# Order of tile sizes in a decoder block kernel: first full tile of 384 tokens and last one of 288, in place of 288 first and 384 last

### What does this kernel compute?

```python
h = concatenate([meta, x], axis=1)                      # 16 meta tokens + 8192
u = rms_norm(h, norm_mix_g)
q, k, v, r, a_lr, c_in, g_gla, g_conf = split(u @ w_in)
log_a = log_sigmoid(a_lr @ w_alpha_up + b_alpha) / 16
o = gla_chunked(q, k, v, log_a)                         # S_t = diag(a_t) S_{t-1} + k_t^T v_t ; o_t = q_t S_t
br_gla = (rms_norm(o) * silu(r)) @ w_gla_o
c = causal_dwconv(c1 * sigmoid(c2), conf_dw_w)          # 31 taps
br_conf = silu(layer_norm(c)) @ w_conf_o
h = h + (sigmoid(g_gla) * br_gla + sigmoid(g_conf) * br_conf) @ w_out
u = rms_norm(h, norm_ffn_g)
a, bv = split(u @ w_up)                                 # 2 x 2816 channels
h = h + (silu(causal_dwconv(a, ffn_dw_w)) * bv) @ w_down   # 3 taps
return rms_norm(h)[:, 16:]
```

### Which lines change?

The order of the tile sizes is turned: ten tiles of 384 and then one of 288, in blocks of 128, 128 and 32. All tiles now run the FFN for all their tokens, so in the first tile the 32 warm-up tokens go through it too and are left out only by the store; the FFN is computed for 4128 tokens in place of 4096. The first tile has four windows of the long convolution in place of three, and the last has three in place of four. Loads and stores of the first and last tile are split to match.

```diff
--- before.py
+++ after.py
@@ -50,7 +50,7 @@
 def full_tiles():
     tiles, r = [], 0
     while r < FULL_TOKENS:
-        size = LEAD + 256 if r == 0 else TTM
+        size = min(TTM, FULL_TOKENS - r)
         tiles.append((r, size))
         r += size
     return tiles
@@ -229,15 +229,7 @@
 
     def blocks(n):
 
-        if n == NP:
-            return [(0, LEAD), (LEAD, 128), (LEAD + 128, 128)]
-        return [(i * 128, 128) for i in range(tokens(n) // 128)]
-
-    def ffn_blocks(n):
-        return [1, 2] if n == NP else [0, 1, 2]
-
-    def ffn_tokens(n):
-        return 256 if n == NP else TTM
+        return [(i, min(128, tokens(n) - i)) for i in range(0, tokens(n), 128)]
 
     def windows(n):
         return -(-tokens(n) // HOP)
@@ -299,7 +291,7 @@
         cmask = sb("cmask_s", [128, 512], BF16)
         walr = sb("walr", [128, 128], BF16)
         wau = sb("wau", [16, 512], BF16)
-        rmask = sb("rmask", [128, 3, TTM], BF16)
+        rmask = sb("rmask", [128, 2, TTM], BF16)
         half = sb("half", [128, 12], F32)
         ssum = {w: sb("ss_" + w, [128, 12], F32) for w in "uhyo"}
         smid = {w: sb("sm_" + w, [128, 12], F32) for w in "uhyoc"}
@@ -684,7 +676,7 @@
             tensor_transposes(pe, 'h', n, HN, lambda b: hn_l.at((n, b)))
             if n + 1 < NT:
                 tensor_v(pe, n + 1, 1)
-            F = ffn_tokens(n)
+            F = tokens(n)
             for i11 in range(11):
                 i, w = weights(pe, n, ('up', i11))
                 for jc in range(2):
@@ -697,7 +689,7 @@
                     tensor_columns(pe, ('ua', n, m), w, jc, U2, 0, F + 2, wait_of)
                     tensor_columns(pe, ('ub', n, m), w, 2 + jc, U2, 2, F + 2)
                 release[i] = ('ub', n, m)
-            fb = [(b, j * 128, 128) for j, b in enumerate(ffn_blocks(n))]
+            fb = all_blocks(n)
             for g in range(2):
                 tensor_rows(pe, n, [('dn', g, j) for j in range(3)], lambda b: ('dn', n, g, b), fb, act_chunk,
                             lambda kc: ps.drained(('ub', n, kc)))
@@ -874,8 +866,7 @@
                                scale=0.5)._wait_ge(*ps.filled(key)).then_inc(*ps.drain(key))
 
         def scalar_rows_squared(act, n, what, line_, when):
-            bs = ffn_blocks(n) if what == 'y' else range(3)
-            for j, b in enumerate(bs):
+            for b in range(3):
                 size = blocks(n)[b][1]
                 act.wait_ge(*when(b))
                 act.activation(out=rs[0:size, b, :] if what == 'y' else HN[0:size, b, :],
@@ -976,15 +967,15 @@
             return sq_x.at((n + 1, b - 1)) if b else sq_o.at((n, 2, 3))
 
         def scalar_final_squares(act, n):
-            for b in ffn_blocks(n):
+            for b in range(3):
                 act.wait_ge(*ps.drained(('dn', n, 1, b)))
-                act.wait_ge(*(sq_y.at((n, b - 1)) if b > ffn_blocks(n)[0] else sq_h.at((n, 2))))
+                act.wait_ge(*(sq_y.at((n, b - 1)) if b else sq_h.at((n, 2))))
                 act.activation(out=junk[:, :], in_=H[n % 2][:, b, :], func=AF.Square,
                                accum_out=ssum['y'][:, b:b + 1]).then_inc(*sq_y.inc((n, b)))
 
         def u2_span(n):
 
-            return (LEAD - 2, LEAD + 256, 0) if n == NP else (0, TTM, 2)
+            return 0, tokens(n), 2
 
         def scalar_u2(act, n, j):
             key = ('Th', n, j)
@@ -1032,7 +1023,7 @@
                 dve.wait_ge(*enb_l.at((NP, 3)))
             elif n:
                 dve.wait_ge(*ex_k.at((n - 1, 3)))
-            mask = rmask[:, 0 if n < NP else 1 if n == NP else 2, 0:TT]
+            mask = rmask[:, 0 if n < NP else 1, 0:TT]
             dve.tensor_tensor_scan(a_B[:, h % 2, 0:TT], mask, a_e[:, h % 3, 0:TT], 0.0, ALU.mult,
                                    ALU.add)._wait_ge(*ex_l.at((n, h))).then_inc(*scan_l.inc((n, h)))
             if n < NP:
@@ -1072,9 +1063,8 @@
             dve.memset(YU[:, :], 0.0)
             dve.memset(rmask[:, :, :], 1.0).then_inc(*setup_v.inc('ones'))
             dve.wait_ge(*setup_v.at('ones'))
-            for j, offs in ((1, (0, LEAD, LEAD + 128)), (2, (0, 128, 256))):
-                for o in offs:
-                    dve.memset(rmask[:, j, o:o + 1], 0.0)
+            for o in (0, 128, 256):
+                dve.memset(rmask[:, 1, o:o + 1], 0.0)
             dve.wait_ge(*consts.at('all'))
             dve.tensor_scalar(negb[:, :], vec[:, V_BA:V_BA + 4], -1.0, None, ALU.mult).then_inc(*setup_v.inc(0))
             vector_u(dve, 0)
@@ -1112,15 +1102,15 @@
 
         def vector_down(dve, n):
             for g in range(2):
-                for b in ffn_blocks(n):
+                for b, (off, size) in enumerate(blocks(n)):
                     key = ('dn', n, g, b)
-                    h = H[n % 2][:, b, g * 512:(g + 1) * 512]
+                    h = H[n % 2][0:size, b, g * 512:(g + 1) * 512]
                     dve.wait_ge(*hn_l.at((n, b)))
-                    dve.tensor_tensor(h, psb[ps.bank(key)][:, 0:512], h,
+                    dve.tensor_tensor(h, psb[ps.bank(key)][0:size, 0:512], h,
                                       ALU.add)._wait_ge(*ps.filled(key)).then_inc(*ps.drain(key))
 
         def vector_final(dve, n):
-            for b in ffn_blocks(n):
+            for b in range(3):
                 h = H[n % 2][:, b, :]
                 dve.wait_ge(*r_set.at(('y', n)))
                 dve.scalar_tensor_tensor(h, h, rstd['y'][:, b:b + 1], fgb[:, :], ALU.mult, ALU.mult)._wait_ge(
@@ -1450,12 +1440,11 @@
             pool_final(pool, NT - 1)
 
         def pool_final(pool, n):
-            bs = ffn_blocks(n)
-            for b in bs:
+            for b in range(3):
                 pool.wait_ge(*sq_y.at((n, b)))
             if n > NP:
                 pool.wait_ge(*ys_l.at((n - 1, 2)))
-            pool_rstd(pool, 'y', ('y', n), bs[0], len(bs), RMS_EPS, D)
+            pool_rstd(pool, 'y', ('y', n), 0, 3, RMS_EPS, D)
 
 
         def load_x(sp, n):
@@ -1470,10 +1459,11 @@
                     sp.wait_ge(*xn_pre.at((n - 2, b)))
             elif n > NP + 1:
                 sp.wait_ge(*y_out[n % 2].at(n - 2))
-            if n == NP:
-                sp.dma_start(out=H[n % 2][0:LEAD, 0, :], in_=src[r0:r0 + LEAD, :]).then_inc(*x_in[n % 2].inc((n, 0)))
-                src_ap = src[r0 + LEAD:r0 + tokens(n), :].rearrange("(b p) d -> p b d", p=128)
-                sp.dma_start(out=H[n % 2][:, 1:3, :], in_=src_ap).then_inc(*x_in[n % 2].inc(n))
+            if n == NT - 1:
+                src_ap = src[r0:r0 + 256, :].rearrange("(b p) d -> p b d", p=128)
+                sp.dma_start(out=H[n % 2][:, 0:2, :], in_=src_ap).then_inc(*x_in[n % 2].inc((n, 0)))
+                sp.dma_start(out=H[n % 2][0:tokens(n) - 256, 2, :],
+                             in_=src[r0 + 256:r0 + tokens(n), :]).then_inc(*x_in[n % 2].inc(n))
             else:
                 nb = len(blocks(n))
                 src_ap = src[r0:r0 + tokens(n), :].rearrange("(b p) d -> p b d", p=128)
@@ -1521,12 +1511,22 @@
             sp.dma_start(out=win[0:HALO, 0, :], in_=ct[size - HALO:size, 2, :]).then_inc(*tail_in.inc(n))
 
         def store_y(sp, n):
-            for b in ffn_blocks(n):
+            for b in range(3):
                 sp.wait_ge(*ys_l.at((n, b)))
-            r0 = full[n - NP][0] - LEAD if n > NP else 0
-            src = H[n % 2][:, ffn_blocks(n)[0]:3, :]
-            sp.dma_start(out=y[r0:r0 + ffn_tokens(n), :].rearrange("(b p) d -> p b d", p=128),
-                         in_=src).then_inc(*y_out[n % 2].inc(n))
+            r0 = full[n - NP][0] - LEAD
+            line_ = y_out[n % 2]
+            if n == NP:
+                sp.dma_start(out=y[0:128 - LEAD, :], in_=H[n % 2][LEAD:128, 0, :]).then_inc(*line_.inc((n, 0)))
+                sp.dma_start(out=y[r0 + 128:r0 + TTM, :].rearrange("(b p) d -> p b d", p=128),
+                             in_=H[n % 2][:, 1:3, :]).then_inc(*line_.inc(n))
+            elif n == NT - 1:
+                sp.dma_start(out=y[r0:r0 + 256, :].rearrange("(b p) d -> p b d", p=128),
+                             in_=H[n % 2][:, 0:2, :]).then_inc(*line_.inc((n, 0)))
+                sp.dma_start(out=y[r0 + 256:r0 + tokens(n), :],
+                             in_=H[n % 2][0:tokens(n) - 256, 2, :]).then_inc(*line_.inc(n))
+            else:
+                sp.dma_start(out=y[r0:r0 + TTM, :].rearrange("(b p) d -> p b d", p=128),
+                             in_=H[n % 2][:, :, :]).then_inc(*line_.inc(n))
 
         def sync_program(sp):
             load_x(sp, 0)
```

### Where does the old version spend its time?

The page is one execution under the profiler, slowest core; times in us unless marked ns, Lnnn a source line. Parts: engine busy times, 40 slices in busy tenths (PEclk is TensorE's granted clock), DMA queues, the critical chain, the costliest instruction groups (busy, mean ns, idle before and its releaser), DMA issues.

```text
span 2867.8 us, 41801 instructions; the slowest of 8 cores (2850.5 to 2867.8 us)
## 1 busy us (share of the span) xinstructions
PE 2531.9 (88%) x14822; PEld 1392.8 (49%) x14822; DVE 1340.8 (47%) x2371; ACT 1112.8 (39%) x2291; POOL 316.7 (11%) x459
## 2 busy tenths in 40 slices
PE   1777874799998998998999999999999999899888
PEld 1433443555545545554554554554554554555554
DVE  1655440444535535446445455454453553543544
ACT  2655432415514524424523532531541541452322
POOL 2221111102001101100100200200200200110010
PEclk9988987899999999999999999999999999999999
DMA  9999979883564555555456456356356456555443
GB/s 176 149 152 170 152 182 143 207 287 137 191 215 167 184 198 191 177 199 204 162 199 213 156 197 235 139 195 232 133 192 228 148 191 211 177 178 203 164 161 146
DMA packets 117120, 526.12 MB, mean 183 GB/s; under 512 B 8895, under 2 KB 46702, under 8 KB 67513
## 3 DMA queue, kind: packets, MB, share of 16 engines
q1 hardware_dynamic: 72562, 474.43, 48.1%
q0 software_dynamic: 38576, 38.59, 12.5%
q10 hardware_dynamic: 5783, 10.42, 1.1%
HBM read 534.18 MB, written 55.05 MB: 205 GB/s over the span
## 4 chain that ended last, share of the span: by engine, by line
PE 64%; DMA 18%; ACT 6%; DVE 5%; POOL 3%; issue 3%; ACTq 1%; another core or an unknown queue 0%; DVEq 0%; SPq 0%; POOLq 0%
PE ps L164 62%; DMA wsc<-weights 12%; DMA win<-ct 5%; ACT junk L170 3%; PE ps L167 2%; ACT SC L170 2%; POOL XN L179 1%; ACT a_e L170 1%; DVE H L188 1%; DMA fgb<-final_norm_g 1%; DVE Z L182 1%; DVE HN L179 1%; DVE HN L188 1%; POOL sr_o L182 1%; ACTq L200 1%
## 5 line engine op out<-in xcount | busy, mean ns | idle before, releaser
L164 PE MATMUL ps<-YU,slot 128*128 128x384 bf16 (+3 forms) x3872 | 619.5, 321 | 0.0
L164 PEld LDWEIGHTS ps<-YU,slot 128*128 128x128 bf16 x3872 | 376.6, 97 | 242.2 <-issue 0.5
L164 PE MATMUL ps<-slot,U 128*128 128x512 bf16 (+1 forms) x2112 | 474.1, 384 | 0.8 <-ACT win L170 0.8
L164 PE MATMUL ps<-U,slot 128*128 128x384 bf16 (+1 forms) x2272 | 394.0, 334 | 42.5 <-DVE HN L188 37.6
L188 DVE SCALAR_TENSOR_TENSOR a_e<-ps,vec,a_e 128x384 f32<-128x384 f32 (+1 forms) x484 | 293.3, 606 | 268.8 <-ACT a_e L170 260.3
L164 PE MATMUL ps<-slot,shared 128*128 128x512 bf16 (+1 forms) x1552 | 342.2, 380 | 2.1 <-POOL shared L182 2.1
L164 PEld LDWEIGHTS ps<-slot,U 128*128 128x128 bf16 (+1 forms) x2112 | 207.7, 99 | 258.7 <-issue 22.9
L164 PEld LDWEIGHTS ps<-U,slot 128*128 128x128 bf16 x2272 | 227.2, 101 | 201.4 <-issue 69.5
L170 ACT ACTIVATE a_e<-ps,vec 128x384 f32<-128x384 f32 (+1 forms) x242 | 160.3, 662 | 342.0 <-PE ps L164 340.9
L170 ACT ACTIVATE junk<-H 128x1024 bf16<-128x1024 f32 x130 | 137.3, 1056 | 394.7 <-DVE H L182 272.5
L164 PEld LDWEIGHTS ps<-slot,shared 128*128 128x128 bf16 (+1 forms) x1552 | 151.0, 98 | 186.6 <-issue 8.7
(11 more groups left out here) (141 smaller groups left out, 2670.3 us busy)
## 6 DMA issues: line engine op xcount, KB each, us to landing
slot<-wsc SPq DMA_DIRECT2D x386, 1024.0 KB, 4.9
wsc<-weights POOLq DMA_DIRECT2D x35, 1024.0 KB, 37.1
slot<-wsc SPq DMA_DIRECT2D x22, 768.0 KB, 4.2
H<-xp SPq DMA_DIRECT2D x10, 1536.0 KB, 18.5
H<-xf SPq DMA_DIRECT2D x10, 1536.0 KB, 10.3
y<-H SPq DMA_DIRECT2D x10, 1536.0 KB, 12.0
win<-ct ACTq DMA_DIRECT2D x10, 240.0 KB, 17.3
win<-ct ACTq DMA_DIRECT2D x10, 196.0 KB
```

Source lines behind the costliest of these rows:

```text
L164: return Step(self, self.engine and self.engine.matmul(*a, **k))
```

### How long did it take before?

| | us |
|---|---|
| median of 3 runs | 2868.64 (2864.85 to 3220.84) |
| profiled execution, its own time | 2869.32 |
| its span, slowest core | 2867.8 |
| TensorE busy (PE) | 2531.9 (88%) |
| VectorE, ScalarE, GpSimd busy | 1340.8, 1112.8, 316.7 |
| PE busy of 50 us: 400 to 450, 450 to 500 | 27.95, 22.59 |
| granted clock there | 0.77, 0.71 |
| PE busy of 225 us: 700 to 925 (one middle tile) | 213.56, clock 0.98 |
| PE busy of 78 us: 2790 to 2868 (end) | 64.93, clock 0.93 |

### Did it help?

Run time stayed within half a per cent, up by 0.33%.

The changed kernel takes 2879.16 us in the median (2872.89 at the lowest of 11 runs), the kernel before 2870.89 us (2862.61 at the lowest of 11). The ratio is 1.0033, with a 95% interval of 1.002 to 1.0045: about 9.5 us slower. The profiled execution has a span of 2879.0 us on its slowest core.

What follows compares the result with a forecast made beforehand. Weight copies were taken to bound the first tile's middle, TensorE its end and most of the last tile. About +35 us in the first and -31 us in the last gave +4, so 2873 us, range 2862 to 2888 us.

Steps and rivals of the forecast that it cites:

- +35 us in the first tile: First tile: added k and q columns, x load, up- and down-projection work and GpSimd merges together cost about +35 us.
- -31 us in the last: Last tile, mostly bound by TensorE: 14.9 us off up matmuls, 13.5 off 320 others, about 2.5 off window and transposes.
- the first tile's FFN: End of first tile, bound by TensorE: up-projection from 256 to 384 tokens +19.8 us, third down-projection row block +9.7 us.
- The small terms beside them: First tile: k and q columns about 2.6 us, larger load of x perhaps 1.5 us, GpSimd merges about 1.5 us.
- The step that said they would vanish: Middle of first tile, bound by weight copies to bfloat16: added gate and branch columns and fourth convolution window should vanish.
- 0.44 ns a column: Last tile's matmuls: price per column, from 19.8 us for 352 matmuls and 128 columns; 96 fewer give 14.9 us on up.
- Blocks of 32 tokens: Last tile, matmuls with tokens as rows: they save nothing, since three blocks stay three, one of 32 tokens.
- 2.7 us were forecast as gained, by k and q: Ahead of last tile's first window: k and q's part of the 13.5 us saved on 320 matmuls with tokens as columns.
- 13.3 us were forecast: Last tile, first window to up-projection: gain from 256 of the 320 other matmuls, plus about 2.5 us for window and transposes.
- the waits stay: Last tile: waits for convolution windows and norms remain as they were; no size given.
- The way to slower that was named: Middle of first tile: fourth window or longer gate projections delay copies, nothing absorbed, about 17 us more, 2890 us; slower 0.02.

### Why was the prediction right in its sum and wrong in its two halves?

The prediction gave 2873 us with a range of 2862 to 2888 us, no change beyond 2%, and +4 us as the sum of +35 us in the first tile and -31 us in the last. Measured were 2879 us and about +9. By means over the eight cores the first tile cost +23.4 us, the last one with its work in the tile ahead gave back 16.0 us, and 1.9 us came in between. Both halves were too large, by 12 and 15 us, and these two misses set each other off: that the sum came within 6 us is luck.

**The main cause of the slower time: the FFN of the 32 warm-up tokens, which now stands in the first tile, where TensorE has no time to spare.** The first tile's FFN grew by a third block of rows and by 128 tokens. The 352 matmuls of its up-projection grew by 19.7 us (38.7 to 58.4) and the stretch of its down-projection by 9.4 us (50.2 to 59.6), means over eight cores. The last tile, with its work in the tile ahead, gave back 16.0 us (19.2 us from its first convolution window on, less 3.2 us ahead of it). The FFN for the 32 warm-up tokens alone, with the old order kept, took 4.7 and 10.7 us in the same two stretches, and that kernel took 2878.6 and 2880.3 us. The other 96 tokens, about 14 of the 29 us, came back as the last tile's 16.0 us. So the extra FFN work by itself makes a kernel of the same time as the changed one; whether the new order as such gains or loses one or two us isn't settled by these runs.

**Right: the first tile's FFN.** The prediction had +19.8 us for the up-projection and +9.7 us for a third block of rows in the down-projection. Measured: +19.7 and +9.4 us. The small terms beside them were too large: 4.1 us were forecast ahead of the first convolution window, 2.6 us of it for k and q, and 1.7 us came, though k and q did take 2.6 us more (8.00 to 10.56 us on one core of each kernel); the 1.5 us for the larger load of x and the 1.5 us for GpSimd's merges had no measurement behind them, and no stretch shows them.

**Right: the tokens moved into the middle of the first tile hide behind the copies of weights.** With the twelve copies of that tile left out, the new order was 19.0 us slower than the old one (2826.63 against 2807.68 us); with the copies it was 8.3 us slower. Leaving them out took the old order to 0.9784 of the kernel before, about 62 us less. The step that said they would vanish was even too careful: from the first tile's first convolution window to its up-projection the kernel took 155.9 us after and 163.4 us before, with TensorE 5.4 us busier and 12.8 us less idle. Without the copies the same stretch took 102.7 us in the new order and 97.7 us in the old one, so of the 12.4 us between the two comparisons 5.0 us is work that was hidden, and 7.4 us is a gain that nobody forecast. The kernel with the old order and the full FFN took 161.5 us, and the one with the new order and full-size transposes 156.3 us, so two traces of each order agree. The last copy is issued 124 us after the first window in the new order and 129 to 131 us after it in the old one, and the up-projection starts 32 us behind that in each. Why the last copy is issued sooner is open; no run tested it. This gain and the small terms made the first tile +23.4 us in place of +35.

**Wrong: the last tile's -31 us.** This term was mis-sized: it took the columns that fall away at their full-clock price and let blocks of 32 rows cost what full ones do. It measured -16.0 us. Its pieces:

- Up-projection: 14.9 us were forecast from 0.44 ns a column. At the full clock that is right: in the kernel with the old order and the FFN over all 288 tokens of the first tile, these took 43.4 us, against 58.5 us for 384, 15.1 us less. In the last tile they took 45.8 us. On seven of the eight cores the granted clock was 0.50 for the first 5 us of them. TensorE had stood idle for 4.38 us, for the norm, and then ran the transposes ahead of them at 0.50. The same idle time stood there before, but the clock was back sooner: on the slowest core it averaged 0.83 in the first 3 us and was 1.00 after them:

```profile
2765.00:2768.00 3.00, 2.60 (x24) 0.50 0.03 5
2768.00:2771.00 3.00, 3.00 (x17) 0.83 0.00 0
2771.00:2774.00 3.00, 3.00 (x20) 1.00 0.00 0
```

  The two levels, half and full (the 0.83 is a mean of both), are the two states of the clock gate that the Trainium skill describes ("TensorE: Matmul & The Clock Gate", What's actually happening), and the trace agrees. With the transposes ahead of the up matmuls made full-size, the stretch fell by 0.9 of the 2.4 us that the clock took; where the low clock begins counts too, and how the 2.4 us divide is open.

- Blocks of 32 tokens: the prediction took them as costing nothing more and nothing less than full ones. They cost more. The last down-projection went from 28.5 to 29.6 us at a clock of 1.00 with 44 of its matmuls in blocks of 32, some 25 ns for each. In the tile before the last, 22 transposes for the last tile took 2.66 us in mixed sizes (clock 0.87 from 2528 to 2531 us) and 1.39 us before, in full ones (clock 1.00). Where the clock stayed at 1.00 throughout, all 24 with the waits between them took 4.64 us in mixed sizes and 3.42 us in full ones, so 1.2 us is the sizes alone. In the new order the clock then fell to 0.50 for 3 to 7 us on all eight cores, from 2.1 to 4.7 us after the first of these transposes on; before it did so on one core. The timeline of TensorE, core 4 of the changed kernel and then core 7 of the kernel before:

```profile
2528.30 2.66 PE L167 MATMUL ps<-identb,XN 32*128 32x32 bf16 x22 [0.88 <-POOL XN L179]
```

```profile
2497.22 1.39 PE L167 MATMUL ps<-identb,XN 128*128 128x128 bf16 x22 [0.88 <-POOL XN L179]
```

  That a small tile saves no time in a lone matmul stands also in the Trainium skill ("TensorE: Matmul & The Clock Gate", Why this matters for your kernels: one matmul with 32 rows of contraction takes the time of one with 128); there the small side is the contraction, here it is the rows of the result, and the 25 ns more are this trace's.

- Ahead of the last tile's first window 2.7 us were forecast as gained, by k and q, and 3.2 us were lost. K and q did fall from 10.56 to 8.01 us on the slowest cores. Against that stood a wait for the load of the window (2.4 us in the mean of the cores, 0.3 us before), the mixed transposes above, the low clock behind them, in which 64 matmuls of a branch took 12.0 us in place of 10.5 us, and 0.9 us more for matmuls with tokens as rows.

- From the first window to the up-projection 13.3 us were forecast (10.8 us for 256 of the 320 matmuls, 2.5 us for window and transposes), and 7.7 us came. The prediction was right that the waits stay: TensorE's idle time was 16.2 us before and 15.7 us after. The miss is in the work. Start to start and without idle time, means over the cores, the 256 matmuls gave back 9.6 us, the window 1.2 us and its transposes 0.3 us; but the 48 transposes of rows, 16 of them small, took 6.7 us in place of 4.3 us, the small attention matmuls 1.0 us more, and the matmuls with tokens as rows 0.3 us more. The mean granted clock of the stretch was 0.93 before and 0.90 after. The timeline of TensorE in the changed kernel, core 4, shows k and q, both window waits and a wait for VectorE's head norms, of 2.49 us; the wait of 4.73 us was 5.81 us before, on core 7:

```profile
2688.81 8.01 PE L164 MATMUL ps<-U,slot 128*128 128x288 bf16 x64
2698.85 0.38 PE L164 MATMUL ps<-win,tables_s 128*128 128x512 bf16 x1 [2.03 <-DMA win<-ct]
...
2704.65 1.01 PE L164 MATMUL ps<-win,tables_s 128*128 128x512 bf16 x2 [4.73 <-DMA win<-ct]
...
2731.63 5.73 PE L164 MATMUL ps<-U,slot 128*128 128x288 bf16 x32 [2.49 <-DVE HN L188]
```

**The way to slower that was named** was that the first tile would absorb nothing, 2890 us. It didn't happen: the stretch ahead of the first tile's up-projection shrank. What the prediction didn't see coming was lost at the other end of the kernel.

### What carries over to other kernels?

When tokens move from one tile to another, price each stage of both tiles by what bounds it there: here a stage that waited for copies took them for nothing, a stage at TensorE's pace took their full price, and a last tile that got a block of 32 rows and a longer stretch of low clock gave back 16 of the 31 us that its columns, window and transposes promised. Matmuls that have tokens as rows of the result are priced by blocks and not by tokens: 4096 tokens in 32 full blocks cost less than 4128 in 33, so a warm-up of 32 tokens is best kept as a block of its own that can be left out, as the kernel before did. To see whether a wait named after a norm or a merge is really its own, take the transfers away that stand ahead of it in an engine's program: here waits of 31.1, 18.0 and 11.8 us fell to 2.1 and 3.5 us and to none.

### What did the runs show of the hardware that wasn't expected?

A stream with small tiles mixed in is slower than the same stream with full ones: some 25 ns for each down-projection matmul with 32 rows of result and 512 columns, at the full clock 4.64 us for 24 mixed transposes with their waits where 24 full ones took 3.42 us, and at the half clock 3.40 us for 22 mixed ones where 22 full ones took 2.50 us. In the tile ahead of the last, the clock fell to 0.50 during or right behind the mixed transposes on all 24 cores of the three profiled kernels of the new order (changed, with full-size transposes ahead of the last up-projection alone, and without copies), and on 7 of the 24 cores of the three of the old order, where these transposes are full; whether the sizes or the lower pace bring it down isn't shown. On seven of eight cores the granted clock stayed at 0.50 for about 5 us after TensorE had taken up steady matmuls again, and with full-size transposes ahead of them for about 3 us on all eight; the same 352 matmuls took 43.4 us in one place and 45.8 us in another.
